# The last norm of a decoder step: weights beside the last units, squares summed per token, the factor applied on the way out of PSUM

## The chip, the cores and the metric

The kernel runs on one core of a Trainium2 chip. The metric is the device time of one execution in microseconds. Each number given for a kernel is a median over several executions; the profile is of one execution.

## What is computed

The reference runs one inference step of a two-layer hybrid decoder (a recurrent layer with RG-LRU and gated DeltaNet, then a sparse attention layer, each followed by a squared-ReLU MLP) for 1024 prompt tokens and 32 sample tokens (8 sequences of 4). What matters here is its last step, a root-mean-square norm over the model width of 1024 of the sum that the second MLP leaves:

```
def rmsnorm(x, g):
    x32 = x.astype(jnp.float32)
    y = x32 * lax.rsqrt(jnp.mean(x32 * x32, axis=-1, keepdims=True) + EPS)
    return (y * g.astype(jnp.float32)).astype(x.dtype)
...
xp = xp + mlp(rmsnorm(xp, norm_mlp[layer]), w_up[layer], w_down[layer])
xs = xs + mlp(rmsnorm(xs, norm_mlp[layer]), w_up[layer], w_down[layer])
...
y_prompt = rmsnorm(xp, norm_final)
y_sample = rmsnorm(xs, norm_final)
```

Everything is float32. The two outputs of this step, y_prompt (1024 x 1024) and y_sample (32 x 1024), are the last that the kernel writes.

## The kernel before

**Layout.** The activations are kept turned: tile x is 128 partitions by 8 by 1056. Channel 128 m + p of token t stands in x[p, m, t]; the 1056 columns are the 1024 prompt tokens and then the 32 sample tokens. A norm's weight is thus one value per partition for each m (the columns of prm; those of the last norm begin at R_FIN), while its factor is one value per column.

**Units.** All large products are done in units. A unit makes 128 output channels for all 1056 tokens in a set of three PSUM banks of 352 columns each. Units with an even number use banks 0 to 2 and odd ones banks 3 to 5, so that VectorE can read one set while TensorE fills the other. Weights are loaded by SyncE (one 256 or 512 KB load a unit), split by GpSimd into a high and a low part (lines 1508 and 1511), and multiplied in three passes (line 1612). The semaphore mm_out counts units done by TensorE, set_free those that VectorE has read.

**The second MLP.** It has 96 units: 8 chunks of 512 hidden channels, each with 4 units up and 8 units down. The 8 down units add into x: when unit m is done, VectorE adds its set to x[:, m, :] (line 2705). In the last chunk the sum in x is then final, so the norm that follows is prepared unit by unit: ScalarE squares x[:, m, :] into one of two buffers (`square`, line 1954), and VectorE adds the square into sumsq, 128 x 1056 (`add_square`, line 2283). The semaphores sq_ready and sq_added count these, eight for each norm. TensorE runs this stage as a loop over chunks, as does ScalarE its squares of the hidden units; VectorE's last chunk is written out behind its loop.

**The last norm.** After the last unit TensorE, ScalarE and VectorE each drain and wait for one another (`mlp_start`, line 335). Then, each step waiting for the one before it:

- TensorE multiplies sumsq by a 128 x 128 tile of ones in three cuts of 352 columns (`norm_sum`, line 1587), which gives the sum over the channels of every token, the same in all 128 partitions.
- VectorE scales it to the mean and adds the small constant (line 2288), ScalarE takes the root (line 1965), VectorE the reciprocal (line 2291), all on rstd, 128 x 1056.
- VectorE multiplies each of the eight x[:, m, :] by its weight and by rstd, in place (line 394), and counts y_r.
- TensorE turns x back, a token tile of 128 tokens (the ninth has 32) in two halves of four 128 x 128 transposes each; such a half fills one PSUM bank and is called a quad here. It uses banks 0 to 3 in turn (line 380) and waits, from the fifth quad on, for the copy of the quad four before.
- ScalarE copies the first halves (line 389) and VectorE the second ones (line 400) into xtok.
- SyncE issues one store for each token tile when both its halves are there (`y_store`, line 311 through `out_dma`): eight of 512 KB and one of 128 KB, and at the end waits for all of them.

TensorE, ScalarE, VectorE and SyncE each work through their instructions in the written order. Waits stand in the code by hand; nothing is reordered.

Of the kernel before, what the change touches and what calls it, by code (L numbers as in the profile page):

```python
# [18 lines left out]
ACT = mybir.ActivationFunctionType  # L19
ALU = mybir.AluOpType  # L20
AX = mybir.AxisListType.X

P = 128
D_MODEL = 1024
KT = D_MODEL // P
# [3 lines left out]
SMP = DEC_BATCH * DEC_SEQ  # L29
TOK = SEQ + SMP  # L30
QB = SEQ // P
# [12 lines left out]
EPS = 1e-6  # L44
# [19 lines left out]
U_REC_IN, U_REC_OUT, U_MLP, U_ATT_IN, U_ATT_OUT = 25, 8, 96, 17, 8  # L64
FIRST = {}
_at = 0
for _name, _n in (("rec_in", U_REC_IN), ("rec_out", U_REC_OUT), ("mlp0", U_MLP), ("att_in", U_ATT_IN),
# [5 lines left out]
R_MIX0, R_MIX1, R_MLP0, R_MLP1, R_FIN, R_CONV, R_BCONV, R_BA, R_BX, R_LAM, R_DN, R_ALL = (  # L73
    0, 8, 16, 24, 32, 40, 104, 108, 112, 116, 120, 121)
# [112 lines left out]
def build(nc, A, O):  # L187

    ctx = ExitStack()
    with ctx:  # L190
# [16 lines left out]
        x = at("x", [P, KT, TOK], F32, X0)  # L207
# [3 lines left out]
        rstd = at("rstd", [P, TOK], F32, S0)  # L211
        ident = at("ident", [P, P], F32, S0 + ROW)
        ones = at("ones", [P, P], F32, S0 + ROW + 512)
        prm = at("prm", [P, P], F32, S0 + ROW + 1024)
        small = at("small", [P, 128], F32, S0 + ROW + 1536)
# [11 lines left out]
        xtok = at("xtok", [P, QB + 1, D_MODEL], F32, M0)  # L227
# [4 lines left out]
        sq = at("sq", [P, 2, TOK], F32, M0 + 12 * ROW)  # L232
        sumsq = at("sumsq", [P, TOK], F32, M0 + 14 * ROW)
# [54 lines left out]
        ps = ctx.enter_context(nc.psum_tensor("ps", [P, 8, 512], F32))  # L288
# [12 lines left out]
        set_free = sem("set_free")  # L301
# [21 lines left out]
        N_FIN = 4  # L323
# [11 lines left out]
        def mlp_start(eng, who):  # L335

            n_seam[who] += 1
            eng.drain().then_inc(S["seam"], 1)
            eng.wait_ge(S["seam"], 3 * n_seam[who])
# [27 lines left out]
                         FT)(first + FT + q, c * 12)  # L367


        def y_pe(pe, norm_sum):  # L370
            norm_sum(N_FIN, 0)
            for k in range(2 * (QB + 1)):
                t, half = k // 2, k % 2
                w = P if t < QB else SMP
                if t == 0:
                    pe.wait_ge(S["y_r"], 4 * (half + 1))
                if k >= 4:
                    pe.wait_ge(S["y_act"] if k % 2 == 0 else S["y_dve"], (k - 4) // 2 + 1)
                for q in range(4):
                    mm = pe.transpose(ps[0:w, k % 4, q * P:(q + 1) * P], x[:, half * 4 + q, t * P:t * P + w], ident[:, :])  # L380
                mm.then_inc(S["y_mm"], 1)

        def y_act(act, norm_root):
            norm_root(N_FIN)
            for k in range(0, 2 * (QB + 1), 2):
                t = k // 2
                w = P if t < QB else SMP
                act.wait_ge(S["y_mm"], k + 1)
                act.activation(xtok[0:w, t, 0:512], ps[0:w, k % 4, :], ACT.Copy).then_inc(S["y_act"], 1)

        def y_dve(dve, norm_mean):
            norm_mean(N_FIN, 0)
            for k in range(KT):
                dve.scalar_tensor_tensor(x[:, k, :], x[:, k, :], prm[:, R_FIN + k:R_FIN + k + 1], rstd[:, :],
                                         ALU.mult, ALU.mult).then_inc(S["y_r"], 1)
            for k in range(1, 2 * (QB + 1), 2):
                t = k // 2
                w = P if t < QB else SMP
                dve.wait_ge(S["y_mm"], k + 1)
                dve.tensor_copy(xtok[0:w, t, 512:1024], ps[0:w, k % 4, :]).then_inc(S["y_dve"], 1)  # L400

        def y_store(sp):
            for t in range(QB + 1):
# [241 lines left out]
        def rest_of_pe(pe, unit, first_unit, norm_sum, mlp):  # L645
            first_unit(2, FIRST["att_in"])
            first = FIRST["att_in"]
# [282 lines left out]
            pe.wait_ge(S["mix_l"], 2 * KT)  # L930
            units(pe, FIRST["att_out"], U_ATT_OUT, 2, unit(KT, xh, xl, CUTS352))
            mlp(1)
            mlp_start(pe, "pe")
            y_pe(pe, norm_sum)

        def rest_of_act(act, own, norm_root, square_unit, mlp):
            act.dma_start(x_spill, x[:, :, :]).then_inc(S["x_spilled"], 16)
# [9 lines left out]
            for u in range(1, N_IDX):  # L947
                act.wait_ge(set_free, FIRST["att_in"] + u + 3)
                for par in range(2):
                    half = slice(IDX_D * par, IDX_D * (par + 1))  # L950
# [182 lines left out]
            act.wait_ge(S["mix_l"], 2 * KT)  # L1133
            units(act, FIRST["att_out"], U_ATT_OUT, 2, square_unit(3, FIRST["att_out"]))
            mlp(1, None)
            mlp_start(act, "act")
            y_act(act, norm_root)

        def rest_of_dve(dve, own, norm_mean, output_units, mlp):
            first = FIRST["att_in"]  # L1140
# [290 lines left out]
                dve.tensor_tensor(xl[:, m, :], oq[:, m, :], xh[:, m, :].bitcast(F32), ALU.subtract).then_inc(S["mix_l"], 1)  # L1431
            output_units(FIRST["att_out"], 3, 32)
            mlp(1, None)
            mlp_start(dve, "dve")
            y_dve(dve, norm_mean)


        @block.sync
# [491 lines left out]
        def _(act):  # L1930
            own = Chain(act, act_chain)
# [3 lines left out]
            for k in range(0, 2 * (QB + 1), 2):  # L1935
                t = k // 2
                w = P if t < QB else SMP
# [10 lines left out]
            def square(n, k, par, xk):  # L1948

                if n:  # L1950
                    act.wait_ge(S["sq_added"], k + (8 * n - 1))
                elif k >= 2:
                    act.wait_ge(S["sq_added"], k - 1)
                act.activation(sq[:, par, :], xk, ACT.Square).then_inc(S["sq_ready"], 1)  # L1954
# [20 lines left out]
            e, w, lw = tmp4[0], tmp4[1], tmp4[2]  # L1975
# [223 lines left out]
            w = SMP  # L2199
# [28 lines left out]
            def mlp(l, next_gain):  # L2228
                n_mlp = SHARED_N[("mlp", l)]
                first = FIRST[f"mlp{l}"]  # L2230
                act.wait_ge(mm_out, first + 2)
                split_hi(n_mlp, R_MLP0 + 8 * l)
                norm_root(n_mlp)
                base_h = l * FF_CHUNKS * FT

                def chunk(c):
                    for q in range(FT):
                        n = c * FT + (base_h + q)
                        act.wait_ge(S["hu_r"], n + 1)
                        act.activation(hs[:, q % 2, :], hu[:, q % 2, :], ACT.Square).then_inc(S["hsq_r"], 1)  # L2240
                        act.wait_ge(S["hsq_r"], n + 1)
                        act.activation(hh[:, q, :], hs[:, q % 2, :], ACT.Copy).then_inc(S["hh_r"], 1)  # L2242

                with act.Fori(0, FF_CHUNKS) as c:
                    chunk(c)

                for m in range(KT):
                    act.wait_ge(set_free, first + U_MLP - KT + m + 3)
                    if next_gain is not None:
                        act.activation(xh[:, m, :], x[:, m, :], ACT.Copy, scale=prm[:, next_gain + m:next_gain + m + 1])\  # L2250
                            .then_inc(S["xh_ready"], 1)
                    square(n_mlp + 1, m, m % 2, x[:, m, :])

            mlp(0, R_MIX1)
            rest_of_act(act, own, norm_root, square_unit, mlp)
# [3 lines left out]
        def _(dve):  # L2259
# [16 lines left out]
            def add_square(n, k, par):  # L2276

                dve.wait_ge(S["sq_ready"], k + (8 * n + 1))
                if n:
                    dve.wait_ge(S["sq_added"], k + 8 * n)  # L2280
                elif k:
                    dve.wait_ge(S["sq_added"], k)
                dve.tensor_tensor(sumsq[:, :], sumsq[:, :], sq[:, par, :], ALU.add).then_inc(S["sq_added"], 1)
# [380 lines left out]
            def mlp(l, next_gain):  # L2664
                n_mlp = SHARED_N[("mlp", l)]
                first = FIRST[f"mlp{l}"]
                for k in range(KT):
                    low_part(n_mlp, k, R_MLP0 + 8 * l)
                norm_mean(n_mlp, 3 - 3 * (first % 2))
                own.then(dve.memset(sumsq[:, :], 0.0))  # L2670
                base_h = l * FF_CHUNKS * FT

                def chunk(c, last):
                    for q in range(FT + 1):
                        if q < FT:
                            n = c * FT + (base_h + q)
                            dve.wait_ge(mm_out, c * 12 + (first + q + 3))

                            if q >= 2:
                                dve.wait_ge(S["hsq_r"], n - 1)  # L2680
                            dve.scalar_tensor_tensor(hu[:, q % 2, :].rearrange("p (a t) -> p a t", a=3),  # L2681
                                                     set_view(first + q, 0, 3)[:, :, 0:352], 0.0, r3, ALU.max, ALU.mult)\
                                .then_inc(S["hu_r"], 1)
                            dve.wait_ge(S["hu_r"], n + 1)
                            dve.sem_inc(set_free, 1)
                        if q:
                            n = c * FT + (base_h + q - 1)
                            dve.wait_ge(S["hh_r"], n + 1)
                            dve.tensor_tensor(hl[:, q - 1, :], hs[:, (q - 1) % 2, :], hh[:, q - 1, :].bitcast(F32), ALU.subtract)\  # L2689
                                .then_inc(S["hl_r"], 1)  # L2690
                    for q in range(KT):
                        add_unit_at(first + FT + q, c * 12, q)
                        if last:
                            if next_gain is not None:
                                low_part(n_mlp + 1, q, next_gain)
                            add_square(n_mlp + 1, q, q % 2)

                with dve.Fori(0, FF_CHUNKS - 1) as c:
                    chunk(c, False)
                chunk(FF_CHUNKS - 1, True)  # L2700
# [34 lines left out]
```

## Time and profile before

| | us |
|---|---|
| runs of the kernel before | 3162.07, 3163.66, 3156.57 |
| their median | 3162.07 |
| span of the profiled execution, first to last instruction | 3160.1 |
| time of the profiled execution beyond its span | not given separately |
| TensorE matmul busy | 2902.4 (92% of the span) |
| VectorE busy | 1371.8 (43%) |
| GpSimd busy | 1082.6 (34%) |
| ScalarE busy | 752.9 (24%) |
| mean granted clock of TensorE | 0.951 |
| mean DMA rate | 48 GB/s |

In the profile PE is TensorE's matmul, PEld its weight load, DVE is VectorE, ACT ScalarE, POOL GpSimd, and SPq or ACTq the DMA issues of SyncE's or ScalarE's queue. L380 is line 380 of the kernel before. PEclk, the granted clock, is 1.00 for 2.4 GHz and 0.50 for 1.2 GHz. "a<-b,c 128x352 f32" is an instruction that writes a from b and c; "<-" in brackets at the end of a row names what ended the idle time before it. The chain of waits goes back from the last instruction: at each step to what released it, or to the instruction before it on its engine. Busy shares are means over stages that differ; they do not tell what bounds the end.

### The profile page before, as it was taken

Reading aid. Unit: us, or ns where it says so; the run is one execution under the profiler, and the core shown is the slowest. Engines: PE = TensorE matmul, PEld = TensorE weight load, DVE = VectorE, ACT = ScalarE, POOL = GpSimd, SP = SyncE. Lnnn points to the kernel's source line nnn. Section 1 sums busy time; section 2 is a strip of 40 time slices with the busy share of each in tenths; the row PEclk is TensorE's granted clock in tenths of the full one; section 3 lists DMA queues with packets and bytes.
Section 4 is the critical chain, followed back from the end, with each engine's and each line's share of the span. In section 5 each row is a group of like instructions: output and inputs, shape, how many; then the busy total and the mean of one; then the engine's idle time right before and its main releaser. Section 6 shows DMA issues by size and latency. Waiting matters only on the chain.

```text
span 3160.1 us, 43161 instructions
## 1 busy us (share of the span) xinstructions
PE 2902.4 (92%) x17441; PEld 2699.3 (85%) x17441; DVE 1371.8 (43%) x1774; ACT 752.9 (24%) x1194; POOL 1082.6 (34%) x649
## 2 busy tenths in 40 slices
PE   5889999997899999999997996988799999999996
PEld 5889869986899999999995994654699999999996
DVE  6568356645432222222366896444343222222225
ACT  4343333321111100001125565433221110001111
POOL 2334313303333334333331221445333334333431
PEclk8999989977999999999999996899899999999997
DMA  4112110012111111111131113300211111111111
GB/s 150 34 34 62 34 30 1 1 31 87 38 37 41 45 44 50 49 44 36 44 111 43 34 47 100 106 27 1 82 40 34 44 43 50 46 50 40 37 46 65
DMA packets 237233, 153.09 MB, mean 48 GB/s; under 512 B 21243, under 2 KB 232884, under 8 KB 236169
## 3 DMA queue, kind: packets, MB, share of 16 engines
q1 hardware_dynamic: 226000, 121.17, 13.5%
q10 hardware_dynamic: 11116, 30.33, 2.7%
q8 instruction: 77, 1.26, 0.2%
q14 instruction: 40, 0.33, 0.0%
HBM read 133.46 MB, written 18.01 MB: 48 GB/s over the span
## 4 chain that ended last, share of the span: by engine, by line
PE 79%; DVE 11%; ACT 4%; issue 2%; POOL 1%; SPq 1%; DMA 1%; ACTq 0%; DVEq 0%; POOLq 0%
PE ps L1612 62%; ACT junk L996 2%; PE ps L807 2%; PE ps L1779 1%; PE ps L1764 1%; PE ps L774 1%; PE ps L1783 1%; DVE hl L2689 1%; DVE uc L2342 1%; PE ps L1689 1%; POOL pr L624 1%; DVE junk L1251 1%; PE ps L860 1%; PE ps L1679 1%; DVE trial L1278 1%
## 5 line engine op out<-in xcount | busy, mean ns | idle before, releaser
L1508 POOL TENSOR_TENSOR w_hi<-w_raw,ones 128x512 fp32r<-128x512 f32 (+1 forms) x250 | 372.4, 1490 | 1571.5 <-PE ps L1612 1454.8
L1612 PE MATMUL ps<-xh,w_hi 128*128 128x352 f32 x2928 | 645.7, 329 | 75.1 <-DVE xl L2640 23.4
L1612 PE MATMUL ps<-xh,w_lo 128*128 128x352 f32 x2928 | 635.5, 325 | 0.0
L1612 PE MATMUL ps<-xl,w_hi 128*128 128x352 f32 x2928 | 635.4, 325 | 0.0
L1612 PEld LDWEIGHTS ps<-xh,w_hi 128*128 128x128 f32 x2928 | 505.2, 191 | 84.9 <-issue 71.3
L1612 PEld LDWEIGHTS ps<-xh,w_lo 128*128 128x128 f32 x2928 | 506.9, 189 | 0.0
L1612 PEld LDWEIGHTS ps<-xl,w_hi 128*128 128x128 f32 x2928 | 502.5, 190 | 0.0
L1511 POOL TENSOR_TENSOR w_lo<-w_raw,w_hi 128x512 fp32r<-128x512 f32 (+1 forms) x250 | 491.5, 1966 | 19.6
L2705 DVE TENSOR_TENSOR x<-x,ps 128x1056 f32<-128x1056 f32 x128 | 160.5, 1254 | 501.7 <-PE ps L1612 501.7
L2240 ACT ACTIVATE hs<-hu 128x1056 f32<-128x1056 f32 x64 | 69.7, 1089 | 1253.3 <-DVE hu L2681 1253.3
L1612 PE MATMUL ps<-hh,w_hi 128*128 128x352 f32 x1536 | 333.1, 325 | 13.7 <-DVE hl L2689 13.7
L1612 PE MATMUL ps<-hh,w_lo 128*128 128x352 f32 x1536 | 331.1, 323 | 0.0
L1612 PE MATMUL ps<-hl,w_hi 128*128 128x352 f32 x1536 | 330.5, 323 | 0.0
L2681 DVE SCALAR_TENSOR_TENSOR hu<-ps,rstd 128x1056 f32<-128x1056 f32 x64 | 80.5, 1257 | 560.6 <-PE ps L1612 560.1
L1612 PEld LDWEIGHTS ps<-hh,w_hi 128*128 128x128 f32 x1536 | 260.8, 189 | 17.9 <-ACT hh L2242 17.9
L1612 PEld LDWEIGHTS ps<-hh,w_lo 128*128 128x128 f32 x1536 | 263.3, 188 | 0.0
L1612 PEld LDWEIGHTS ps<-hl,w_hi 128*128 128x128 f32 x1536 | 261.0, 188 | 0.0
L624 POOL TENSOR_SCALAR pr<-pr,rden 128x128 f32<-128x128 f32 (+7 forms) x64 | 118.7, 1871 | 180.7 <-DVE rden L1359 180.7
L1545 POOL TENSOR_TENSOR dn_lo<-dn_lm,cst 128x512 f32<-128x512 f32 (+1 forms) x49 | 67.3, 1407 | 189.7 <-ACT dn_lm L2161 189.7
L2689 DVE TENSOR_TENSOR hl<-hs,hh 128x1056 fp32r<-128x1056 f32 x64 | 115.0, 1808 | 7.2 <-DVE hu L2681 4.2
L2342 DVE SCALAR_TENSOR_TENSOR uc<-ub,prm,uc 128x1080 f32<-128x1080 f32 x48 | 95.0, 1979 | 25.4 <-ACT uc L1990 24.3
L1954 ACT ACTIVATE sq<-x 128x1056 f32<-128x1056 f32 (+1 forms) x40 | 43.2, 1083 | 242.3 <-DVE x L2647 191.8
(376 smaller groups left out, 3055.1 us busy)
## 6 DMA issues: line engine op xcount, KB each, us to landing
w_raw<-in_w_up SPq DMA_DIRECT2D x64, 512.0 KB, 4.1
w_raw<-in_w_down SPq DMA_DIRECT2D x128, 256.0 KB, 2.8
w_raw<-in_w_in_rec SPq DMA_DIRECT2D x24, 512.0 KB, 3.9
x_spill<-x ACTq DMA_DIRECT2D x2, 4224.0 KB, 13.8
x<-x_spill ACTq DMA_DIRECT2D x4, 2112.0 KB, 8.1
w_raw<-in_w_in_att SPq DMA_DIRECT2D x16, 512.0 KB, 3.8
kpg<-in_cache_k SPq DMA_DIRECT2D x64, 128.0 KB, 2.0
vpg<-in_cache_v SPq DMA_DIRECT2D x64, 128.0 KB, 2.0
```

The costliest lines, as they stand in the source:

```text
L624: pool.tensor_scalar(pr[n % 2][:, g, 0:w], pr[n % 2][:, g, 0:w], rden[:, a % 8:a % 8 + 1], None, ALU.mult)\
L807: pe.matmul(ps[:, out_bank(n), :], vtok[:, k - 1, kv * P:(kv + 1) * P], ptt[:, (c - 1) % 2, :], start=k == 1, stop=k == i + 1).then_inc(S[ ...
L996: ins = act.activation(junk[0:pn, junk_off[q]:junk_off[q] + w], s, ACT.Sign, scale=-1.0, bias=trial[0:pn, q:q + 1].bitcast(F32), accum_out ...
L1508: pool.tensor_tensor(w_hi[:, j % 2, 0:n], w_raw[:, j % 2, 0:n], ones[:, 0:1].to_broadcast([P, n]), ALU.mult).then_inc(w_hi_done, 1)
L1511: pool.tensor_tensor(w_lo[:, j % 2, 0:n], w_raw[:, j % 2, 0:n], w_hi[:, j % 2, 0:n].bitcast(F32), ALU.subtract).then_inc(w_split, 1)
L1545: pool.tensor_tensor(dn[f"lo{l}"][c % 2][0:w, :, 0:w], dn["lm"][0:w, :, 0:w], cst[0:w, C_LEVEL + l:C_LEVEL + l + 1, 0:w].to_broadcast([w, ...
L1612: mm = pe.matmul(ps[:, 3 * (j % 2) + t, 0:n], w[:, j % 2, k * P:(k + 1) * P], r[:, k, c0:c0 + n], start=(k == 0 and p == 0), stop=(k == kt ...
L2240: act.activation(hs[:, q % 2, :], hu[:, q % 2, :], ACT.Square).then_inc(S["hsq_r"], 1)
L2342: ins = dve.scalar_tensor_tensor(uc[:, 0:UB - 3], ub[:, i:i + UB - 3], prm[:, at_w:at_w + 1], uc[:, 0:UB - 3], ALU.mult, ALU.add)
L2681: dve.scalar_tensor_tensor(hu[:, q % 2, :].rearrange("p (a t) -> p a t", a=3), set_view(first + q, 0, 3)[:, :, 0:352], 0.0, r3, ALU.max, A ...
L2689: dve.tensor_tensor(hl[:, q - 1, :], hs[:, (q - 1) % 2, :], hh[:, q - 1, :].bitcast(F32), ALU.subtract)\
L2705: dve.tensor_tensor(xm, xm, set_view(j, 0, 3)[:, :, 0:352], ALU.add).then_inc(set_free, 1)
```

## The change

The mathematics is the same; the weight and the factor are applied in two places in place of one.

- **Weights.** In the last eight units ScalarE, behind each square, waits for that square and multiplies x[:, m, :] in place by the last norm's weight; it counts y_r.
- **The common wait** of the three engines after the last unit is gone, on all three.
- **Sums per token.** The eighth square is not added to sumsq any more. TensorE multiplies, for each of the nine token tiles, the tile of sumsq (now seven squares) as the loaded operand by two columns of ones; the result is 128 tokens by 2 columns, in bank 7. It does the same with the eighth square itself, and adds it in PSUM. The sum of a token so stands in the partition of that token. Between the two rounds the first three quads are turned.
- **Factor.** Mean, root and reciprocal are made of 128 x 9 values (y_ms, y_fac).
- **Quads.** They use seven banks, 0 to 2, 6, and 3 to 5, in an order that takes the first halves of three tiles first; a quad waits for the copy of the quad seven before it, and the first quads for the banks of the last two units.
- **Copies.** ScalarE's and VectorE's copies out of PSUM multiply by the token's factor, which is now one value per partition.

The stores are as before.

```diff
-        def y_pe(pe, norm_sum):
-            norm_sum(N_FIN, 0)
-            for k in range(2 * (QB + 1)):
...
+        J_END = FIRST["mlp1"] + U_MLP - 1
+        Y_BANKS = [3 * ((J_END + 1) % 2) + k for k in range(3)] + [6] + [3 * (J_END % 2) + k for k in range(3)]
+        Y_QUADS = [(t, half) for half in range(2) for t in range(3)] + [(t, half) for t in range(3, QB + 1) for half in range(2)]
+
+        def y_pe(pe):
+
+            def sums(tile, first):
+                for t in range(QB + 1):
+                    w = P if t < QB else SMP
+                    mm = pe.matmul(ps[0:w, 7, 2 * t:2 * t + 2], tile[:, t * P:t * P + w], ones[:, 0:2],
+                                   start=first and t == 0, stop=not first, skip_group_check=True)
+                return mm
+
+            def quad_turn(i):
+                t, half = Y_QUADS[i]
                 w = P if t < QB else SMP
...
+                if i == 0:
+                    pe.wait_ge(set_free, J_END + 2)
+                    pe.wait_ge(S["y_r"], 4)
+                elif i == 3:
+                    pe.wait_ge(set_free, J_END + 3)
+                    pe.wait_ge(S["y_r"], KT)
+                if i >= 7:
+                    t_old, half_old = Y_QUADS[i - 7]
+                    pe.wait_ge(S["y_dve"] if half_old else S["y_act"], t_old + 1)
                 for q in range(4):
-                    mm = pe.transpose(ps[0:w, k % 4, q * P:(q + 1) * P], x[:, half * 4 + q, t * P:t * P + w], ident[:, :])
+                    mm = pe.transpose(ps[0:w, Y_BANKS[i % 7], q * P:(q + 1) * P], x[:, half * 4 + q, t * P:t * P + w], ident[:, :])
                 mm.then_inc(S["y_mm"], 1)
...
+            pe.wait_ge(S["sq_added"], 8 * N_FIN + 7)
+            sums(sumsq, True)
+            for i in range(3):
+                quad_turn(i)
+            pe.wait_ge(S["sq_ready"], 8 * N_FIN + 8)
+            sums(sq[:, (KT - 1) % 2, :], False).then_inc(S["ss_mm"], 1)
+            for i in range(3, len(Y_QUADS)):
+                quad_turn(i)
+
+        y_ms = small[:, 108:108 + QB + 1]
+        y_fac = small[:, 117:117 + QB + 1]
+
+        def y_act(act):
+            act.wait_ge(S["ms_ready"], N_FIN + 1)
+            act.activation(y_ms, y_ms, ACT.Sqrt).then_inc(S["rt_ready"], 1)
+            act.wait_ge(S["rstd_ready"], N_FIN + 1)
+            for i, (t, half) in enumerate(Y_QUADS):
+                if half == 0:
+                    w = P if t < QB else SMP
+                    act.wait_ge(S["y_mm"], i + 1)
+                    act.activation(xtok[0:w, t, 0:512], ps[0:w, Y_BANKS[i % 7], :], ACT.Copy, scale=y_fac[0:w, t:t + 1])\
+                        .then_inc(S["y_act"], 1)
+
+        def y_dve(dve, own):
+            own.then(dve.memset(y_ms, 1.0))
+            dve.wait_ge(S["ss_mm"], N_FIN + 1)
+            own.then(dve.tensor_scalar(y_ms[:, 0:QB], ps[:, 7, 0:2 * QB:2], 1.0 / D_MODEL, EPS, ALU.mult, ALU.add))
+            dve.tensor_scalar(y_ms[0:SMP, QB:], ps[0:SMP, 7, 2 * QB:2 * QB + 1], 1.0 / D_MODEL, EPS, ALU.mult, ALU.add)\
+                .then_inc(S["ms_ready"], 1)
+            dve.wait_ge(S["rt_ready"], N_FIN + 1)
+            dve.reciprocal(y_fac, y_ms).then_inc(S["rstd_ready"], 1)
+            dve.wait_ge(S["rstd_ready"], N_FIN + 1)
+            for i, (t, half) in enumerate(Y_QUADS):
+                if half:
+                    w = P if t < QB else SMP
+                    dve.wait_ge(S["y_mm"], i + 1)
+                    dve.tensor_scalar(xtok[0:w, t, 512:1024], ps[0:w, Y_BANKS[i % 7], :], y_fac[0:w, t:t + 1], None, ALU.mult)\
+                        .then_inc(S["y_dve"], 1)
...
             mlp(1)
-            mlp_start(pe, "pe")
-            y_pe(pe, norm_sum)
+            y_pe(pe)
...
                     square(n_mlp + 1, m, m % 2, x[:, m, :])
+                    if next_gain is None:
+                        act.wait_ge(S["sq_ready"], 8 * (n_mlp + 1) + m + 1)
+                        act.activation(x[:, m, :], x[:, m, :], ACT.Copy, scale=prm[:, R_FIN + m:R_FIN + m + 1])\
+                            .then_inc(S["y_r"], 1)
...
-                            add_square(n_mlp + 1, q, q % 2)
+                            if next_gain is not None or q < KT - 1:
+                                add_square(n_mlp + 1, q, q % 2)
```

ScalarE and VectorE lose their `mlp_start` before the last norm in the same way.

## Rows read from the trace of the kernel before

**Rows 1.** The page, chain that ended last: share of the span by engine.
```profile
PE 79%; DVE 11%; ACT 4%; issue 2%; POOL 1%; SPq 1%; DMA 1%; ACTq 0%; DVEq 0%; POOLq 0%
```

**Rows 2.** The same chain in order of time, 3080 to the end: start us, us, what.
```profile
3117.13 1.26 DVE x L2705
...
3118.41 1.09 ACT sq L1954
...
3119.53 1.26 DVE sumsq L2283
...
3120.93 3.88 PE ps L1587 x6
...
3124.90 1.27 DVE rstd L2288
...
3126.26 1.09 ACT rstd L1965
...
3127.37 6.76 DVE rstd L2291
...
3134.16 9.93 DVE x L394 x8
...
3144.13 10.54 PE ps L380 x68
...
3154.70 0.68 DVE xtok L400
```

**Rows 3.** Timeline, 3095 to 3162: start us, us, what, [idle before <- releaser].
```profile
3112.59 1.09 ACT L1954 ACTIVATE sq<-x 128x1056 f32<-128x1056 f32 x1 [4.74 <-DVE x L2705]
...
3113.71 1.26 DVE L2283 TENSOR_TENSOR sumsq<-sumsq,sq 128x1056 f32<-128x1056 f32 x1 [1.15 <-ACT sq L1954]
...
3146.05 9.13 SPq L311 DMA_DIRECT2D out_y_prompt<-xtok  x8
...
3146.99 0.69 DVE L400 COPY xtok<-ps 128x512 f32<-128x512 f32 x1 [1.02 <-PE ps L380]
...
3148.70 0.69 DVE L400 COPY xtok<-ps 128x512 f32<-128x512 f32 x1 [1.01 <-PE ps L380]
...
3155.46 0.84 SPq L311 DMA_DIRECT2D out_y_sample<-xtok  x1
```

**Rows 4.** Windows: stretch, length, busy by engine, PEclk, DMA share, GB/s.
```profile
3117.00:3121.00 4.00, 0.15 (x2) 0.10 (x1) 2.51 (x2) 1.08 (x1) 0.00 (x0) 0.80 0.00 0
3146.00:3147.00 1.00, 1.00 (x7) 1.00 (x6) 0.01 (x1) 0.60 (x1) 0.00 (x0) 0.50 0.10 41
3150.00:3151.00 1.00, 1.00 (x10) 1.00 (x9) 0.67 (x1) 0.38 (x2) 0.00 (x0) 0.95 0.73 303
3152.00:3153.00 1.00, 1.00 (x12) 1.00 (x11) 0.74 (x2) 0.72 (x2) 0.00 (x0) 1.00 1.01 418
3158.00:3159.00 1.00, 0.00 (x0) 0.00 (x0) 0.00 (x0) 0.00 (x0) 0.00 (x0) 0.50 0.68 225
```

**Rows 5.** Groups by line and form: count, busy us, mean ns, idle before.
```profile
L2250 ACT ACTIVATE xh<-x,prm 128x1056 fp32r<-128x1056 f32 x8 | 9.4, 1180 | 31.2 <-DVE x L2705 31.2
...
L1033 ACT ACTIVATE pr<-ps,mx 128x512 f32<-128x512 f32 x8 | 5.5, 687 | 14.2 <-DVE mx L1302 14.1
...
L1359 DVE RECIPROCAL rden<-den 128x4 f32<-128x4 f32 x16 | 2.7, 166 | 1.1 <-ACT pr L1033 1.0
```

**Rows 6.** Light f32 products: timeline of weight loads 655 to 682, windows of granted clock.
```profile
659.93 1.86 PEld L1859 LDWEIGHTS ps<-kq_s,s 128*128 128x128 f32 x16
...
663.36 6.95 PEld L1859 LDWEIGHTS ps<-kq_s,s 128*128 128x128 f32 x32
...
660.00:661.70 1.70, 1.70 (x17) 1.70 (x16) 1.70 (x5) 0.00 (x0) 0.00 (x0) 1.00 0.00 0
664.00:670.00 6.00, 6.00 (x29) 6.00 (x30) 0.00 (x0) 0.41 (x1) 0.00 (x0) 0.50 0.00 0
```

**Rows 7.** Line 1587, matmuls of the sums by ones: min/median/max ns.
```profile
L1587 PE MATMUL ps<-sumsq,ones x30: 459/459/927, 60.7 to 3124.0; 128*128 128x352 f32 x30
```

More of the change, by code:

```diff
@@ L367, in mlp_loads @@
                          FT)(first + FT + q, c * 12)
-        def y_pe(pe, norm_sum):
-            norm_sum(N_FIN, 0)
-            for k in range(2 * (QB + 1)):
-                t, half = k // 2, k % 2
-                w = P if t < QB else SMP
[L375 to L378, printed above, removed]
+        J_END = FIRST["mlp1"] + U_MLP - 1
+        Y_BANKS = [3 * ((J_END + 1) % 2) + k for k in range(3)] + [6] + [3 * (J_END % 2) + k for k in range(3)]
@@ L379, in y_pe @@
                 for q in range(4):
-                    mm = pe.transpose(ps[0:w, k % 4, q * P:(q + 1) * P], x[:, half * 4 + q, t * P:t * P + w], ident[:, :])
+                    mm = pe.transpose(ps[0:w, Y_BANKS[i % 7], q * P:(q + 1) * P], x[:, half * 4 + q, t * P:t * P + w], ident[:, :])
                 mm.then_inc(S["y_mm"], 1)
[L383 to L400, printed above, removed]
+            pe.wait_ge(S["sq_added"], 8 * N_FIN + 7)
@@ L1135, in rest_of_act @@
             mlp(1, None)
-            mlp_start(act, "act")
-            y_act(act, norm_root)
+            y_act(act)
         def rest_of_dve(dve, own, norm_mean, output_units, mlp):
@@ L1433, in rest_of_dve @@
             mlp(1, None)
-            mlp_start(dve, "dve")
-            y_dve(dve, norm_mean)
+            y_dve(dve, own)
         @block.sync
```

## The prediction

> **What bounds the kernel now.** The share of the chain of waits by engine [rows 1] says that TensorE bounds the program as a whole, 79% of what ended last. The change does not touch that stage. So the view to read is the same chain in order of time, from the last matmul unit to the end [rows 2]. The last unit's matmuls end at 3117.1, just ahead of the add at 3117.13; the execution ends at 3160.1. These 43 us are a serial tail in which one engine works at a time: VectorE adds the last unit into x (1.26 us), ScalarE squares it (1.09), VectorE adds the square to the sums (1.26), TensorE sums over the partitions with the ones (3.88), VectorE makes the mean (1.27), ScalarE takes the root (1.09), VectorE the reciprocal of 128x1056 values (6.76), and then multiplies all eight tiles of x (9.93). Only then come the last 68 of the 72 transposes (10.54) with their copies, the last copy ending at 3155.4.
>
> The end is not set by the last copy alone. The first store is issued at 3146.05 and the last at 3155.46 [rows 3]. The stored bytes are 1056 x 1024 x 4 = 4.325 MB. In the microsecond of the first issue the DMA share is 0.10, so data starts about 0.85 us behind the issue; at 3152 the engines are full (1.01, 418 GB/s), and they run dry 0.68 into the microsecond from 3158 [rows 4]. From there to the end are 1.4 us; I take 1.45. At 418 GB/s the bytes need 10.35 us. So no schedule ends earlier than first issue + 0.85 + 10.35 + 1.45 = first issue + 12.65; before, it was 14.0.
>
> **The change, part by part.** *Weights on ScalarE.* Eight products of 128x1056 with a weight per partition are added beside the last eight units. The like product costs 1.18 us [rows 5]. ScalarE idles 4.74 us before each square there [rows 3]; the new wait (for its own square) holds only this product and the next unit's square, and VectorE's add of that square is asked for one unit later. Seven cost nothing, hidden under the matmuls; without that cover they would cost 1.2 us each. The eighth runs from 3119.5 to 3120.75, and only the second halves of the transposes need it: nothing either.
>
> *The seam.* Three drains and a common wait go; what they guarded is taken over by waits per bank and per tile. They cost about 0.15 us between 3120.79 and 3120.93 [rows 2], and TensorE may now start at 3117.10.
>
> *Sums by products with ones.* The f32 products take two instructions each (six for three cuts in [rows 2]), so nine products are 18 instructions, and there are two rounds. The nearest rows are f32 products with 8 moving columns behind a full weight load [rows 6]: 16 loads in 1.86 us, 0.11 apart, at the full granted clock, and 32 in 6.95, 0.214 apart, at half. Counting the 32-wide pair at a quarter, a round is 16.5 steps: 1.85 us at 2.4 GHz, 3.55 at 1.2. I take these; fewer columns can hardly save, since the spacing already is that of the loads.
>
> The first round needs the sums of seven rows; the seventh is added at 3113.71 to 3115.0 [rows 3]. So it runs from 3117.10 to 3118.95, under the last add and square, which before left TensorE idle. The twelve transposes of the first halves follow. A transpose costs 0.214 us at half clock (eight in the 1.71 us from one copy of VectorE to the next [rows 3], with a share of 0.50 [rows 4]), as the loads of [rows 6] do; at full clock I take half of that, as there.
>
> *The clock.* Before, the granted share is 0.80 over 3117 to 3121: it falls from 1.00 to 0.50 some 2.3 us after the last dense matmul (1.6 of the 4 us at half) [rows 4]. Would the new light products hold it? In [rows 6] a run of them begins at 1.00 and is at 0.50 a few microseconds on, with TensorE never idle. So I let the clock fall where it fell before, near 3119.4. Four transposes then cost 0.44 and eight 1.7: 3121.1. The last square is ready at 3119.5, so the second round starts without waiting and ends at 3124.65. At full clock throughout it would end at 3122.1; these are the two bounds of this term.
>
> *Factor.* In place of 1.27 + 1.09 + 6.76 + 9.93 = 19.05 us stand two tiny scalings, a root and a reciprocal of 9 columns. A reciprocal of 4 columns takes 0.17 us [rows 5]; I take 0.2 for each of the four and 0.07 for each of five hand-overs (0.02 to 0.14 in [rows 2]): 1.1 us, between 0.8 and 1.5. The factor is there at 3125.75. TensorE meanwhile turns quad 3 (four transposes, 0.86): 3125.5, so it is not late.
>
> *Copies with the factor.* On VectorE I take 0.7 us as now (0.69 [rows 3]). On ScalarE an instruction of this size that reads PSUM with an operand per partition takes 0.69 [rows 5]; less is hardly to be had, and up to 1.2 us would still keep pace with the stores behind the first. The first token tile is out at 3126.45, its store issued at 3126.55, 19.5 us sooner than now.
>
> *Behind it.* TensorE has seven banks, so seven quads can be turned ahead; a later quad waits for the copy of the one seven before, and all quads behind it wait too. With half clock a quad takes 0.86 us, a tile 1.7, while a store of 0.52 MB takes 1.26. Stores 0 to 2 come from quads turned early; before, the clock came back some 6 us into the transposes (from 3144.13 [rows 2] to just after 3150 [rows 4]), which here is about 3130.6. Stores then would be ready at 3126.55, 3127.4, 3128.3, 3129.7, 3131.4, 3132.3 and on every 0.9: the DMA engines stay full from 3127.4. End = 3126.55 + 12.65 = 3139.2. That is 20.9 us under the span of 3160.1. The median of the runs shown is 3162.07, 1.97 above the span; so **3141.2 us**. Were the data to flow at the mean rate of before (4.325 MB in 11.75 us), it would be 1.4 more.
>
> **A rule against the trace.** Between 3146 and 3152 TensorE did nothing but transposes, and the granted share rose from 0.50 to 1.00 [rows 4]. The Trainium skill, TensorE: Matmul & The Clock Gate, Part 4: PE-mode transpose, holds that the full clock does not engage for transposes. By that rule the time would be that of the second rival below; this trace speaks against it.
>
> **Rivals.** *1, the clock holds.* If it stays at 1.00 through both rounds, the second ends at 3122.1, the first store is issued at 3124.0, the end is 3136.65, the time **3138.6**. For it: TensorE no longer idles. Against: [rows 6]. The point at which the clock falls need not be the same in each execution, so I give it 0.22.
>
> *2, the clock stays at half to the end.* From 3124.65 fifteen quads at 0.86 take 12.85: 3137.5. The last copy ends and the last store is issued near 3138.3, and 0.85 + 0.3 of data + 1.45 give 3140.9, a time of **3142.9**. Against it stands [rows 4]; for it, that the waits for copies leave TensorE small gaps. 0.10.
>
> *3, the early part is not early.* TensorE may not start at 3117.10, because a wait or the way out of its loop holds it until the last square (3119.5). Then 3.55 + 2.55 + 3.55 end at 3129.15, the store is issued at 3131.05, the end 3143.7, the time **3145.7**. The change would then not do what it says. Against: the seventh sum is done two microseconds before. 0.06.
>
> *4, slower.* The products with ones run unpipelined, each instruction waiting for the one before it, since nine groups add into one bank. The price is at most the longest of the old products, 0.927 us [rows 7]; 36 x 0.927 = 33.4 in place of 5.4 makes +28.0: **3169.2**, slower. It decides against the change from 0.73 us each, (20.9 + 5.4) / 36. The spacings of 0.11 and 0.214 [rows 6] speak against it. 0.02.
>
> **How the numbers follow.** The forecast's own case has 0.57, the rivals 0.22, 0.10, 0.06 and 0.02; 0.03 is left for a difference that the scatter of the runs swallows. One run stands 5.5 us below the median shown and one 1.6 above. The range goes from rival 1 less 5.5 to rival 3 plus 1.6: 3133.1 to 3147.3. All cases but the last two are faster by far more than 0.2% (6.3 us, about what a measurement of this kernel can tell from no change): faster 0.95, same 0.03, slower 0.02.
>
> **What would show it.** Right: TensorE goes on within 0.2 us of the last unit; 18 light instructions in 1.9 us; the second round near 3.5 us with a share of 0.50; a root and a reciprocal of some 0.2 us; the first store of y near 3126.5; from then to the end 12.7 us with the DMA engines full. Wrong: a hole on TensorE after the loop, a product with ones above 0.3 us, a copy with the factor above 1.2, or stores that leave the DMA engines idle in between.

## The result and the profile after

The changed kernel takes 3140.97 us (median of 4 runs, 3135.44 to 3142.16) against 3160.26 (4 runs, 3156.57 to 3163.66); the ratio is 0.9935 (95% interval 0.9922 to 0.9949), so it is faster by 19.3 us. The profiled execution has a span of 3140.0 us.

The chain of waits in order of time answers to [rows 2]: start us, us, what.

```profile
3076.39 43.92 PE ps L1645 x270
3120.31 1.83 PE ps L379 x18
3122.14 1.46 PE ps L396 x12
3123.60 1.84 PE ps L379 x18
3125.43 7.04 PE ps L396 x60
...
3132.50 0.74 DVE xtok L435
```

The last unit's matmuls (L1645 now, L1612 before) end at 3120.31, and TensorE stays on the chain until the last transpose: 18 products with the seven sums, three quads, 18 products with the eighth square, fifteen quads. No wide root or reciprocal and no wide product with the factor is left. From 3120.31 to the end are 19.7 us; before, they were 43.0, from the end of this row of the same view at 3117.1:

```profile
3079.86 37.24 PE ps L1612 x230
```

This stretch is called the tail below. It is 23.3 us shorter, of which the stages ahead of it, which the change touches only by ScalarE's eight products, took back 3.2 in this pair of executions.

The timeline of the tail, with the columns of [rows 3], shows what runs beside TensorE:

```profile
3119.99 2.06 PEld L379 LDWEIGHTS ps<-ones,sumsq 128*128 128x128 f32 x18
...
3120.34 1.25 DVE L2743 TENSOR_TENSOR x<-x,ps 128x1056 f32<-128x1056 f32 x1 [2.15 <-PE ps L1645]
...
3121.63 1.08 ACT L1987 ACTIVATE sq<-x 128x1056 f32<-128x1056 f32 x1 [3.52 <-DVE x L2743]
...
3122.75 1.18 ACT L2288 ACTIVATE x<-x,prm 128x1056 f32<-128x1056 f32 x1
...
3125.54 0.17 DVE L425 TENSOR_SCALAR small<-ps 128x8 f32<-128x8 f32 x1 [3.93 <-PE ps L379]
3125.74 0.15 DVE L426 TENSOR_SCALAR small<-ps 32x1 f32<-32x1 f32 x1
3125.93 0.21 ACT L413 ACTIVATE small<-small 128x9 f32<-128x9 f32 x1 [2.00 <-DVE small L426]
3126.17 0.21 DVE L429 RECIPROCAL small<-small 128x9 f32<-128x9 f32 x1 [0.28 <-ACT small L413]
...
3127.24 7.65 SPq L311 DMA_DIRECT2D out_y_prompt<-xtok  x8
...
3134.99 1.13 SPq L311 DMA_DIRECT2D out_y_sample<-xtok  x1
```

The first round stands under the last add and square. The factor takes 0.98 us from the end of the products (3125.43) to the first copies (3126.41); before, mean, root, reciprocal and the eight products with the factor took 19.05, the products alone 9.93. The first store is issued at 3127.24, 6.9 us after the last unit (before: 29.0).

The copies by line and form, with the columns of [rows 5]:

```profile
L419 ACT ACTIVATE xtok<-ps,small 128x512 f32<-128x512 f32 x8 | 5.1, 690 | 0.7 <-PE ps L396 0.4 <-DVE small L429 0.3
...
L435 DVE TENSOR_SCALAR xtok<-ps,small 128x512 f32<-128x512 f32 x8 | 5.6, 747 | 0.4
```

Windows of the tail, with the columns of [rows 4]:

```profile
3120.00:3122.00 2.00, 2.00 (x20) 1.98 (x19) 1.27 (x2) 0.37 (x1) 0.00 (x0) 1.00 0.00 0
...
3130.00:3132.00 2.00, 2.00 (x21) 1.93 (x20) 1.76 (x3) 1.51 (x3) 0.00 (x0) 1.00 1.01 414
...
3136.00:3138.00 2.00, 0.00 (x0) 0.00 (x0) 0.00 (x0) 0.00 (x0) 0.00 (x0) 0.53 1.02 418
```

The granted clock stays at 1.00 until TensorE is done, and the DMA engines are full while the stores run; in [rows 4] the clock is at 0.50 for most of the tail.

### The profile page after: what moved, and what is told of

It is laid out like the page before. It is cut to its first block, busy times and chain, and to the rows that moved or that the text cites. A ratio compares the mean times of both kernels' runs of the same rounds, so it can differ in the third digit from the quotient of the medians.

```text
span 3140.0 us, 43219 instructions
## 1 busy us (share of the span) xinstructions
PE 2904.8 (93%) x17471; PEld 2703.9 (86%) x17471; DVE 1351.4 (43%) x1767; ACT 762.0 (24%) x1202; POOL 1084.8 (35%) x649
## 4 chain that ended last, share of the span: by engine, by line
PE 80%; DVE 11%; ACT 4%; issue 2%; POOL 1%; SPq 1%; DMA 1%; ACTq 0%; DVEq 0%; POOLq 0%
PE ps L1645 62%; ACT junk L1031 2%; PE ps L843 2%; PE ps L1812 1%; PE ps L1797 1%; PE ps L810 1%; PE ps L1816 1%; DVE hl L2726 1%; DVE uc L2379 1%; PE ps L1722 1%; POOL pr L660 1%; DVE junk L1285 1%; PE ps L896 1%; PE ps L837 1%; DVE trial L1312 1%
## 5 line engine op out<-in xcount | busy, mean ns | idle before, releaser
L1645 PE MATMUL ps<-xh,w_hi 128*128 128x352 f32 x2928 | 646.7, 329 | 75.2 <-DVE xl L2677 23.4
L1645 PE MATMUL ps<-xh,w_lo 128*128 128x352 f32 x2928 | 636.9, 325 | 0.0
L1645 PE MATMUL ps<-xl,w_hi 128*128 128x352 f32 x2928 | 636.7, 326 | 0.0
L1645 PEld LDWEIGHTS ps<-xh,w_hi 128*128 128x128 f32 x2928 | 506.1, 192 | 85.0 <-issue 71.3
L1645 PEld LDWEIGHTS ps<-xh,w_lo 128*128 128x128 f32 x2928 | 508.1, 190 | 0.0
L1645 PEld LDWEIGHTS ps<-xl,w_hi 128*128 128x128 f32 x2928 | 503.6, 190 | 0.0
L1645 PE MATMUL ps<-hh,w_hi 128*128 128x352 f32 x1536 | 333.2, 325 | 13.7 <-DVE hl L2726 13.7
L1645 PE MATMUL ps<-hh,w_lo 128*128 128x352 f32 x1536 | 331.1, 323 | 0.0
L1645 PE MATMUL ps<-hl,w_hi 128*128 128x352 f32 x1536 | 330.5, 323 | 0.0
L1645 PEld LDWEIGHTS ps<-hh,w_hi 128*128 128x128 f32 x1536 | 260.9, 189 | 17.9 <-ACT hh L2275 17.9
L1645 PEld LDWEIGHTS ps<-hh,w_lo 128*128 128x128 f32 x1536 | 263.4, 188 | 0.0
L1645 PEld LDWEIGHTS ps<-hl,w_hi 128*128 128x128 f32 x1536 | 261.0, 188 | 0.0
L2379 DVE SCALAR_TENSOR_TENSOR uc<-ub,prm,uc 128x1080 f32<-128x1080 f32 x48 | 92.8, 1933 | 25.5 <-ACT uc L2023 24.3
```

The lines of the kernel that those rows point to most:

```text
L1645: mm = pe.matmul(ps[:, 3 * (j % 2) + t, 0:n], w[:, j % 2, k * P:(k + 1) * P], r[:, k, c0:c0 + n], start=(k == 0 and p == 0), stop=(k == kt ...
L2379: ins = dve.scalar_tensor_tensor(uc[:, 0:UB - 3], ub[:, i:i + UB - 3], prm[:, at_w:at_w + 1], uc[:, 0:UB - 3], ALU.mult, ALU.add)
```

## The experiments

All tails are read as above: from the end of the last unit's matmuls to the end of the execution. The changed kernel again and the version with an earlier first store have five executions each, the others one.

**The changed kernel again** (no edit).

> The changed kernel itself once more, timed with more rounds. Theory A, the difference of the two profiled spans (20.1 us, of which the tail gave 23.4 and the stages ahead of it took 3.2) is a tail that is steady and a rest that scatters: the tail is 19.5 to 19.9 us again with a share of 1.00 to the last transpose, while the span may differ by some us, and the ratio comes out between 0.9925 and 0.9940. Theory B, the clock falls in some executions as it did in the forecast: a tail of 21 to 23 us.

Measured: 3137.15 us (5 runs, 3134.28 to 3141.82) against 3161.23 (9 runs), ratio 0.9928 (0.9914 to 0.9941). The span of its profile is 3132.4, the chain:

```profile
3112.73 1.83 PE ps L379 x18
3114.57 1.46 PE ps L396 x12
3116.03 1.83 PE ps L379 x18
3117.86 7.04 PE ps L396 x60
...
3124.93 0.74 DVE xtok L435
```

The tail is 19.7 us again, while the last unit ends 7.6 us earlier than in the first profile. Theory A: the tail is steady and the rest scatters. So parts of a few us are judged below by tails, not by times.

**TensorE starts behind the last square.**

```diff
             pe.wait_ge(S["sq_added"], 8 * N_FIN + 7)
+            pe.wait_ge(S["sq_ready"], 8 * N_FIN + 8)
             sums(sumsq, True)
```

> Edit: TensorE waits for the last square before the first round of products with ones, so nothing of its tail runs under the last add and square. Measure: the tail, from the last unit's last matmul to the end of the execution (43.0 us before, 19.7 us after the change). Theory A, the clock held in the changed kernel because TensorE went on without a pause: with 2.4 us of idling put in, the granted share falls to 0.50 within a few us, the two rounds take about 3.5 us each, the transposes 0.21 each, and the tail is 25 to 27 us. Theory B, the clock would have held anyway for so short a time: rounds stay at 1.85 us, and the tail is 19.7 + 2.4 = 22.1 us, the overlap alone.

Measured: tail 25.5 us, the last unit ending at 3115.47. The row of the timeline that has TensorE's wait, its chain and three windows:

```profile
3118.02 3.75 PE L379 MATMUL ps<-ones,sumsq 128*128 128x2 f32 x18 [2.55 <-ACT sq L1988]
```
```profile
3118.02 3.75 PE ps L379 x18
3121.77 2.75 PE ps L396 x12
3124.52 1.88 PE ps L379 x18
3126.40 7.04 PE ps L396 x60
```
```profile
3115.50:3118.00 2.50, 0.00 (x0) 0.01 (x1) 1.27 (x2) 1.17 (x2) 0.00 (x0) 0.93 0.00 0
3118.00:3120.00 2.00, 1.98 (x10) 2.00 (x10) 0.00 (x0) 1.08 (x1) 0.00 (x0) 0.50 0.03 8
...
3124.00:3126.00 2.00, 2.00 (x19) 2.00 (x17) 0.00 (x0) 0.00 (x0) 0.00 (x0) 0.88 0.00 0
```

TensorE idles 2.55 us and finds the clock at half. The first round takes 3.75 in place of 1.83 us, the twelve transposes 2.75 in place of 1.46; then the clock is back. Theory A, at the low end, since only one round is slow. The early start is worth 5.8 us: 2.55 of overlap and 3.2 of clock. What is left of the gain, 43.0 - 25.5 = 17.5 us, is not due to the early start; no run divides it further between the factor and the order of the quads.

**Four times the first round.**

```diff
             sums(sumsq, True)
+            for _ in range(3):
+                sums(sumsq, True)
```

> Edit: the first round of products with ones is done four times instead of once (the result is the same), so that light products run for 7.4 us at full clock in place of 1.85. Theory A, light products hold the clock: the share stays 1.00, each round takes 1.85 us, and the tail is 19.7 + 5.5 = 25.2 us. Theory B, they do not count, and the clock held in the changed kernel only because the light stretch was short: the share falls to 0.50 inside the four rounds, the later ones take 3.5 us each, and the tail is 29 to 33 us.

Measured: tail 32.8 us, theory B. The 72 instructions take 12.57 us; their row of the chain, and windows from the end of the last unit (3115.99) on:

```profile
3115.99 12.57 PE ps L379 x72
```
```profile
3116.00:3118.00 2.00, 2.00 (x20) 1.97 (x20) 1.27 (x2) 0.69 (x1) 0.00 (x0) 1.00 0.00 0
3118.00:3120.00 2.00, 2.00 (x13) 2.00 (x12) 0.00 (x0) 1.57 (x2) 0.00 (x0) 0.54 0.00 0
3120.00:3124.00 4.00, 4.00 (x21) 3.97 (x21) 0.00 (x0) 0.00 (x0) 0.00 (x0) 0.50 0.00 0
```

TensorE is busy without a gap, yet the share falls 2.2 us into the light products (0.54 over 3118 to 3120 is 0.16 us at 1.00 and the rest at half) and stays at half while they last. Twenty instructions run in the first 2 us, 21 in 4 us later. Here light products alone lost the clock as idling did.

**Three quads ahead of both rounds.** The same work in another order:

```diff
-            pe.wait_ge(S["sq_added"], 8 * N_FIN + 7)
-            sums(sumsq, True)
             for i in range(3):
                 quad_turn(i)
+            pe.wait_ge(S["sq_added"], 8 * N_FIN + 7)
+            sums(sumsq, True)
             pe.wait_ge(S["sq_ready"], 8 * N_FIN + 8)
```

> Edit: the first three quads are turned ahead of the first round of products with ones, so that the two rounds (36 light instructions, 3.7 us) follow each other without transposes between them; the work is the same. Theory A, it is the transposes between the rounds that kept the clock in the changed kernel: the share falls to 0.50 within or right behind the two rounds, later quads take 0.86 us each until it rises, the last copy comes 1 us or more later, and the tail is 19.7 to 21.5 us. Theory B, 3.7 us of light products are too few to lose the clock in any order: the share stays 1.00 to the last transpose, tail 19.5 to 19.9.

Measured: tail 19.85 us. The last unit ends at 3112.7, the two rounds run from 3114.0 to 3117.9. The first store, the last copies, and windows:

```profile
3119.70 7.80 SPq L311 DMA_DIRECT2D out_y_prompt<-xtok  x8
...
3122.80 4.23 DVE L435 TENSOR_SCALAR xtok<-ps,small 128x512 f32<-128x512 f32 x5 [0.20 <-PE ps L396]
```
```profile
3116.00:3118.00 2.00, 2.00 (x20) 1.97 (x20) 0.00 (x0) 0.33 (x1) 0.00 (x0) 1.00 0.00 0
3118.00:3120.00 2.00, 2.00 (x13) 2.00 (x13) 1.65 (x5) 1.34 (x3) 0.00 (x0) 0.61 0.00 0
3120.00:3121.50 1.50, 1.50 (x9) 1.50 (x8) 0.94 (x2) 1.22 (x3) 0.00 (x0) 0.50 0.64 265
3121.50:3123.00 1.50, 1.50 (x14) 1.50 (x13) 0.95 (x2) 0.82 (x2) 0.00 (x0) 0.88 1.03 423
```

The tail lies in the bands of both theories; the share and the last copy decide, for theory A. The share falls right behind the two rounds, though transposes have begun, and is back within the last of these windows. The last copy ends 14.3 us after the last unit in place of 12.9. The tail is only 0.2 us longer, since the stores cover it: the first is issued as early as in the changed kernel, its data start some 0.8 us later, within the third window (hence 0.64), and from there the DMA engines stay full. So it is the transposes between the rounds that keep the clock in the changed kernel.

**Four banks for the quads.**

```diff
-                if i >= 7:
-                    t_old, half_old = Y_QUADS[i - 7]
+                if i >= 4:
+                    t_old, half_old = Y_QUADS[i - 4]
```

(and `i % 4` for `i % 7` in the three places that choose the bank)

> Edit: four PSUM banks for the turned quads in place of seven (a quad waits for the copy of the one four before). Theory A, behind the first store the stores set the end (12.7 us from its issue): the copies get a little later, the DMA engines stay full, and the tail is 19.5 to 20.1 us with the first store as early. Theory B, the copies set the pace: with half the banks turning and copying no longer overlap in full, the last copy comes 1 us or more later and the tail is 20.7 us or more.

Measured: tail 19.9 us, the last unit ending at 3118.35, first store 6.93 us after it as before the edit, last copy at 14.2:

```profile
3125.28 7.86 SPq L311 DMA_DIRECT2D out_y_prompt<-xtok  x8
```
```profile
3131.85 0.74 DVE xtok L435
```

Theory A: seven banks bring the last copy 1.3 us forward and the end 0.2.

**Without the prompt's stores.** Only the 32 sample tokens are stored; y_prompt is left out.

> Edit: the stores of the eight prompt tiles are left out, only the 32 sample tokens are stored (y_prompt is not written). Theory A, the stores set the end: without them the end is the last copy, 12.9 us after the last unit, + 0.1 + about 3 us for one small store, so a tail of 15.5 to 16.5 us. Theory B, the copies and the wait for the last small store set it: a tail of 19 us or more.

Measured: tail 15.5 us, the last unit ending at 3113.92. The last copy ends 12.9 us after it, as in the changed kernel, and the one store, issued 0.1 later, ends the execution in 2.4:

```profile
3120.03 6.82 DVE L435 TENSOR_SCALAR xtok<-ps,small 128x512 f32<-128x512 f32 x9
...
3126.97 0.37 SPq L311 DMA_DIRECT2D out_y_sample<-xtok  x1
```

Theory A: behind the last copy the stores hold the end 4.2 us longer than one small store would.

**The weights alone.** The kernel before, with ScalarE's eight products beside the last units, waits to match, and on VectorE:

```diff
-                dve.scalar_tensor_tensor(x[:, k, :], x[:, k, :], prm[:, R_FIN + k:R_FIN + k + 1], rstd[:, :],
-                                         ALU.mult, ALU.mult).then_inc(S["y_r"], 1)
+                dve.tensor_tensor(x[:, k, :], x[:, k, :], rstd[:, :], ALU.mult).then_inc(S["y_r"], 1)
```

> The kernel before with one part of the change: the weights are applied by ScalarE beside the last eight units, and VectorE multiplies x by the wide factor alone. Theory A, the weights were free on VectorE since one instruction did both products: its eight instructions stay near 1.25 us (1.31 before), and the tail is 42.3 to 43.1 us. Theory B, moving the weights is part of the gain: eight instructions at 0.7 us or less and a tail of 39 us or less.

Measured: tail 41.6 us, the last unit ending at 3123.7. From the groups by line and form, from its chain, and a window (columns of [rows 4]):

```profile
L395 DVE TENSOR_TENSOR x<-x,rstd 128x1056 f32<-128x1056 f32 x8 | 9.4, 1253 | 0.0
```
```profile
3140.80 9.45 DVE x L395 x8
...
3150.29 9.10 PE ps L380 x68
```
```profile
3153.00:3154.00 1.00, 1.00 (x10) 1.00 (x9) 0.69 (x1) 0.27 (x1) 0.00 (x0) 0.85 0.94 389
```

The instructions are as in theory A, 1.25 us, but the tail is 0.7 us below its band and 1.4 below that of the kernel before. The eight give 0.5 us of this (9.45 for 9.93 in [rows 2]). The clock came back 29.6 us after the last unit in place of 33.0, which made the 68 transposes 9.10 us long, not 10.54, and so the stores ended sooner; why it came back sooner is open. This one execution took 3167.15 us, longer than every run of the kernel before, as its last unit ended 6.6 us later than in the profile before; why is open too. The weights on ScalarE thus bring 0.5 us by themselves. That they are what allows the factor to wait until the copies is argued from the layout: in a tile turned back to tokens the factor is one value per partition, the weight is not.

**A version with an earlier first store.** The second round is done for token tiles 0 and 1 first and their factor made at once; the other seven tiles follow with their own factor, with sums in a bank of their own.

```diff
+            sums(sumsq, True, 0, QB + 1)
+            quad_turn(0)
+            pe.wait_ge(S["sq_ready"], 8 * N_FIN + 8)
+            sums(last, False, 0, G1).then_inc(S["ss_mm"], 1)
+            quad_turn(1)
+            sums(last, False, G1, G1 + 2)
+            quad_turn(2)
+            quad_turn(3)
+            sums(last, False, G1 + 2, QB + 1).then_inc(S["ss_mm"], 1)
+            for i in range(4, len(Y_QUADS)):
+                quad_turn(i)
...
+            for g, (t0, t1) in enumerate(GROUPS_Y):
```

> A version that is to beat the changed kernel: the eighth square is summed and the factor made for token tiles 0 and 1 first, and for the other seven behind them, with one quad turned between the rounds in place of three and six banks for quads, the seventh for the second group's sums. If the first store and 12.7 us behind it set the end (theory A): the weight of the eighth tile of x is there 3.6 us after the last unit, the quad after it at 4.1, the copy at 4.9, the first store is issued near 5.0 in place of 6.9, and the tail is 17.6 to 18.2 us; in the median of the runs some 1.7 us, too little to be told from none. If other things than the first store set the end (theory B; stores that starve between tile 1 and tile 2, or a clock that falls): the tail stays at 19 us or more.

Measured: tail 18.3 us, 0.1 above theory A's band; 3137.05 us (5 runs), ratio 0.9927 (0.9913 to 0.9940). Its timeline, the last unit ending at 3117.04:

```profile
3119.51 0.61 PE L383 MATMUL ps<-ones,sq 128*128 128x2 f32 x4
...
3120.98 1.26 ACT L430 ACTIVATE xtok<-ps,small 128x512 f32<-128x512 f32 x2 [0.23 <-DVE small L444]
3121.55 1.41 DVE L450 TENSOR_SCALAR xtok<-ps,small 128x512 f32<-128x512 f32 x2 [0.60 <-PE ps L400]
...
3122.38 7.92 SPq L311 DMA_DIRECT2D out_y_prompt<-xtok  x8
```

The first store comes 5.34 us after the last unit (6.93 in the changed kernel), 0.3 later than reckoned: VectorE waited 0.60 us for the quad that needs the weight of x's eighth tile. The tail follows it by 1.4 us. The share is 1.00 from 3117 to 3129 here too, with quads between the parts of the second round. In the times this cannot be told from the changed kernel (0.9927 and 0.9928).

## Why the prediction was right, and where not

The predicted median was 3141.2 us, in 3133.1 to 3147.3; measured were 3140.97 and, in the second set, 3137.15. By its own steps:

- **The tail as what to look at, and the wide steps that go.** Right. The one wait for 19.05 us of mean, root, reciprocal and products has become 0.98 us; reckoned were 1.1. Without the early start, 17.5 of the 23.3 us remain (TensorE behind the last square).
- **Light products.** Right at full clock: 1.83 us a round against 1.85. Half clock showed 3.75 against 3.55.
- **The clock.** This step failed. The prediction let the clock fall "where it fell before, near 3119.4", 2.3 us after the last unit, and so took 1.7 us for eight transposes and 3.55 for the second round. It held; the second round ended 5.1 us after the last unit, not 7.55, and the first store was issued 6.9 us after it, not 9.45. The likelier case was thus the wrong one: what came is the first rival, whose tail (3136.65 - 3117.1 = 19.55 us) was measured as 19.7. The prediction had it right that TensorE can be busy without a gap and still lose the clock (four times the first round), but missed that the first three quads between the rounds keep it (three quads ahead of both rounds).
- **The stores.** Right. "First issue + 12.65" was 12.73 in the changed kernel and 12.96 in the version with an earlier first store. That floor is also why the bank count and a late clock cost only 0.2 us each.
- **Copies with the factor.** 0.69 us on ScalarE, as taken; 0.75 on VectorE, for 0.69 without a factor. At the end of the chain only the last one counts.
- **Weights on ScalarE.** Right: 1.18 us each, and ScalarE still idles 3.52 us ahead of the next square.
- **The median.** That it agreed to 0.2 us was luck. The tail shrank by 2.4 us more than the forecast's case, and the median of before that it was set against, 3162.07, came down by 1.8 to 3160.26 with a fourth run; both together would have put the changed kernel at 3137.0. The 4.0 us from there to 3140.97 lie outside the tail: in the profiled execution the stages ahead of it ended 3.2 us later than before. The measured gain of 19.3 us and the 24.1 of the second set lie on both sides of the forecast 20.9 and of the tail's 23.3; the scatter of the stages ahead, 7.6 us between two profiles of one kernel, is larger than the clock's part.

The prediction also read [rows 6] as one run of light products. Between its two rows stand eight products of another kind:

```profile
661.71 1.76 PEld L1799 LDWEIGHTS ps<-dn_rr,dn_xti 128*128 128x128 f32 x8
```

They have 128 columns each. The share there fell near 661.8 (0.53 over 661.7 to 663.3), 1.9 us into the first light run and 0.1 behind the start of these eight. So denser products right behind a light stretch did not keep the clock in that place; why transposes did in the tail is not shown.

The second rival did not occur: no run kept half clock to the end. Nor did the third and fourth: TensorE went on at once, and the products ran 0.1 us apart.

Why the stages ahead of the tail scatter was not tried. But for ScalarE's eight products they are the same in both kernels.

## What to carry to other kernels

Where a norm ends a kernel, look for the form in which its factor is one value per partition. Here mean, root and reciprocal of nine columns took 1 us where those of 1056 took 9, and the 9.9 us of products with the factor went into the copies out of PSUM, with the weight applied beside work that was still running. Fill TensorE's wait at the end of a matmul stage, and try denser work (here transposes) between light products: in one piece they lost the clock here. Read the granted clock in the trace afterwards, since [rows 6] shows that denser work behind light products does not always keep it. When the last stage ends in stores that fill the DMA engines, look at the first store's time first: here copies that ended 1.3 to 1.4 us later cost 0.2.

## What the runs showed of the hardware

- The granted clock fell 2.2 to 2.3 us after the last dense matmul when TensorE idled (before, TensorE behind the last square) and just as early, at 2.2, when it ran 2-column products without a gap (four times the first round). With 1.83 us of such products, twelve transposes and another 1.84 us it stayed at 1.00 (the changed kernel). With 3.87 us of them in one piece behind the twelve transposes it fell 5.7 us after the last unit (three quads ahead of both rounds).
- Transposes of f32 tiles held the full clock and brought it back. In the changed kernel the share is 1.00 through all sixty transposes behind the second round. In the run with TensorE behind the last square it rose from 0.50 some 9 us after the last unit, when the first twelve transposes had just been done; before, it rose during transposes alone, from 0.50 at 3146 to 1.00 at 3152 [rows 4]. The Trainium skill, TensorE: Matmul & The Clock Gate, Part 4: PE-mode transpose, has it that the full clock does not engage for them; these traces speak against it.
- A product of 128 x 128 by 2 columns in f32 took about what its two weight loads took: 1.83 us for 18 instructions at full clock and 3.75 at half, where the 18 loads took 3.69; this is close to the rows with 8 columns [rows 6].
